# Moving dot products between tiles of a gates stage, and reordering the loads at the start of a down projection

## The edit

The number of dots behind each group was the same pattern (ten a tile) in all tiles until the 128 slots were used up. It becomes six in the first tile, ten in the next five, and eleven in the last seven. In the down stage three quarters of the residual's load are issued behind a wait for the second set's terms, three weight pieces are issued ahead of that wait, and the load of those terms waits for the stores of the first eight up blocks and not for all.

```diff
-    DOTS_AFTER = [1, 1, 1, 2, 1, 1, 1, 2]
+    DOTS_AFTER, DOTS_FIRST, DOTS_MORE = [1, 1, 1, 2, 1, 1, 1, 2], [0, 0, 1, 1, 1, 1, 1, 1], [1, 1, 2, 1, 1, 2, 1, 2]
+    dots_after = [DOTS_FIRST] + [DOTS_AFTER] * 5 + [DOTS_MORE] * (G_TILES - 6)
...
-                for _ in range(DOTS_AFTER[group % STEPS]):
+                for _ in range(dots_after[group // STEPS][group % STEPS]):
...
             for n in range(4):
+                if n == 1:
+                    sp.wait_ge(terms_loaded[1], 32)
                 sp.dma_start(y[:, 4 * n:4 * n + 4, :], rows("x2")[:, 4 * n:4 * n + 4, :]).then_inc(y_loaded[n], 16)
-                if n < AHEAD:
-                    core.load_piece(sp, (AT_DOWN + n) % RING, AT_DOWN + RING + n)
+                if n == 0:
+                    core.load_pieces(sp, AT_DOWN + RING, AT_DOWN + RING + AHEAD)
...
                     for parity in range(2):
                         act.wait_ge(sparse.gates_stored[parity], 16 * ((G_TILES + 1 - parity) // 2))
+                        act.wait_ge(up_blocks.stored[parity], 16 * VSET)
+                    load_terms(1)
+                    for parity in range(2):
                         act.wait_ge(up_blocks.stored[parity], 16 * (N_KEYS // 2))
-                    load_terms(1)
```

## The computation

```python
def block(args):
    xt, it, gt = args                                   # tokens, expert ids, gates
    u = jnp.take(u_tab, it, axis=0).astype(xt.dtype)
    vsel = jnp.take(v_tab, it, axis=0).astype(xt.dtype)
    a = jnp.einsum('td,tkd->tk', xt, u).astype(jnp.float32)
    c = (gt * jax.nn.gelu(a, approximate=False)).astype(xt.dtype)
    return jnp.einsum('tk,tkd->td', c, vsel)
...
x = x + peer(rmsnorm(x, g_ffn), ...)
y = rmsnorm(x, g_final)
```

## Where the time went without the edit

| | |
|---|---|
| median of 3 runs | 4914.31 us |
| profiled execution: its own time, its span | 4915.87 us, 4914.0 us |
| granted TensorE clock, mean | 0.993 |
| TensorE busy | 4833.8 us, 98% |
| VectorE, ScalarE, GpSimd busy | 66%, 30%, 58% |
| chain that ended last, TensorE's share | 93% |
| one weight load of a piece's matmul (24 a piece) | 188 ns |
| gathers of the up table, issue to landing | 6.0 to 14.3 us, median 8.4 |

### Its profile

How to read it: one execution, slowest core, us unless ns; L and a number is a source line. 1 busy time by engine, 2 the same in 40 slices (tenths; PEclk the granted TensorE clock), 3 DMA queues, 4 the chain that set the end, 5 groups by cost and what they waited for, 6 DMA issues and landing times.

```text
span 4914.0 us, 78844 instructions
## 1 busy us (share of the span) xinstructions
PE 4833.8 (98%) x32224; PEld 4723.9 (96%) x32224; DVE 3250.2 (66%) x4242; ACT 1498.2 (30%) x2899; POOL 2845.9 (58%) x1650
## 2 busy tenths in 40 slices
PE   8999999999999999999999999999999999999998
PEld 8999999999998879999999999999999999999998
DVE  5877777773423544217577777667666998888855
ACT  5333333332423432102211226666662000000001
POOL 7200000003333435555277879999997999999986
PEclk9999999999999999999999999999999999999999
DMA  7333333335343536523344448999998888888852
GB/s 271 117 129 128 129 127 127 122 130 149 108 150 128 202 137 220 194 87 128 125 145 141 142 154 322 337 337 337 335 336 298 303 313 307 305 313 305 316 185 105
DMA packets 343207, 1013.06 MB, mean 206 GB/s; under 512 B 39728, under 2 KB 132112, under 8 KB 307232
## 3 DMA queue, kind: packets, MB, share of 16 engines
q1 hardware_dynamic: 165776, 526.23, 31.7%
q0 software_dynamic: 36864, 268.45, 14.6%
q10 hardware_dynamic: 140208, 213.34, 12.2%
HBM read 882.26 MB, written 126.76 MB: 205 GB/s over the span
## 4 chain that ended last, share of the span: by engine, by line
PE 93%; DVE 4%; POOL 1%; DMA 1%; ACT 1%; issue 1%; ACTq 0%; POOLq 0%; DVEq 0%; SPq 0%
PE ps L248 22%; PE ps L252 21%; PE ps L250 21%; PE ps L761 7%; PE ps L762 7%; PE ps L760 7%; PE ps L2823 1%; PE ps L1153 1%; PE ps L1593 1%; PE ps L1170 1%; DMA ex_gate<-gate 0%; POOL w_lo L221 0%; DVE in_sums L681 0%; PE ps L1559 0%; PE ps L2516 0%
## 5 line engine op out<-in xcount | busy, mean ns | idle before, releaser
L218 POOL TENSOR_SCALAR w_hi<-w_raw 128x1024 fp32r<-128x1024 f32 x678 | 778.4, 1148 | 1903.5 <-PE ps L762 1079.7
L221 POOL TENSOR_TENSOR w_lo<-w_raw,w_hi 128x1024 fp32r<-128x1024 f32 x678 | 1711.7, 2525 | 56.6
L248 PE MATMUL ps<-h_hi,w_hi 128*128 128x416 f32 (+1 forms) x3552 | 1051.5, 330 | 1.0 <-ACT later_beside L410 1.0
L252 PE MATMUL ps<-h_hi,w_lo 128*128 128x416 f32 (+1 forms) x3552 | 1034.7, 326 | 0.0
L250 PE MATMUL ps<-h_lo,w_hi 128*128 128x416 f32 (+1 forms) x3552 | 1026.6, 323 | 0.0
L248 PE MATMUL ps<-ex_c_hi,w_hi 128*128 128x416 f32 x2048 | 718.0, 351 | 5.8 <-DVE ex_y L3123 4.0
L252 PE MATMUL ps<-ex_c_hi,w_lo 128*128 128x416 f32 x2048 | 717.3, 350 | 0.0
L250 PE MATMUL ps<-ex_c_lo,w_hi 128*128 128x416 f32 x2048 | 717.3, 350 | 0.0
L248 PEld LDWEIGHTS ps<-h_hi,w_hi 128*128 128x128 f32 x3552 | 623.2, 188 | 8.9 <-issue 4.8
L250 PEld LDWEIGHTS ps<-h_lo,w_hi 128*128 128x128 f32 x3552 | 622.6, 189 | 6.2
L252 PEld LDWEIGHTS ps<-h_hi,w_lo 128*128 128x128 f32 x3552 | 620.0, 188 | 2.5
(11 more groups left out here) (373 smaller groups left out, 9243.1 us busy)
## 6 DMA issues: line engine op xcount, KB each, us to landing
w_raw<-weights SPq DMA_DIRECT2D x906, 512.0 KB, 3.9
up<-up_out ACTq DMA_DIRECT2D x128, 208.0 KB, 6.4
gate<-g_sb_g ACTq DMA_DIRECT2D x13, 2048.0 KB, 13.7
proj<-rows_out ACTq DMA_DIRECT2D x97, 272.0 KB, 3.4
ex_up<-up ACTq DMA_DIRECT2D x16, 832.0 KB, 8.1
ex_gate<-gate ACTq DMA_DIRECT2D x16, 832.0 KB, 17.4
sp_first<-proj ACTq DMA_DIRECT2D x48, 272.0 KB, 3.5
sp_first<-up ACTq DMA_DIRECT2D x15, 832.0 KB, 7.6
```

The costliest lines, as they stand in the source:

```text
L218: pool.tensor_scalar(self.whi[:, to, :], self.raw[:, slot, :], 1.0, 1.0, ALU.mult, ALU.mult).then_inc(self.hi_done, 1)
L221: pool.tensor_tensor(self.wlo[:, to, :], self.raw[:, slot, :], self.whi[:, to, :].bitcast(F32), ALU.subtract).then_inc(self.split_done, 1)
L248: pe.matmul(acc, hi, x, start=first, stop=False)
L252: mm = pe.matmul(acc, lo, x, start=False, stop=last)
```

## Timing with the edit

The kernel now needs 4.0% more time.

The changed kernel takes 5103.68 us (median of 6 runs, 5095.96 to 5118.09) against 4912.77 us before: a ratio of 1.040, 95% interval 1.0386 to 1.0414, or 191 us more. The profiled execution took 5106.47 us, its span is 5104.5 us, the mean granted clock 0.982 (0.993 before).

A forecast was written before the change was run, and what follows sets the result against it. TensorE, busy 98% of the span, was taken to bound the kernel where the change acts. First tile +18, later late dots +55, vanished one-hot waits -7 gave +66 us: 4980 us, range 4940 to 5010.

The forecast's parts named there:

- That the split stands behind a late dot: GpSimd's loop, gates stage: gather of row s waits for dot s - 3, split behind it; first tile's TensorE wait about 9 us.
- That a tile of the next five loses TensorE's time at two dots only, 3.4 to 6.7 us each,: Tiles 1 to 5: twice a tile a late dot takes 12.0 us against 5.3 in hand; eleven cost 37 to 73 us.
- That a stalled TensorE loses only the wait: Gates stage: the sum counts TensorE's waits only, with no term for longer matmul time; not stated in the prediction.
- That the last tiles cost nothing once the shortage is made up: Gates stage, tiles 7 to 12: nothing in the sum; the last late dot counted is one in tile 6.
- That the down stage comes out at zero: Down stage: terms land earlier, but the residual's second quarter lands after TensorE wants it; about zero.
- The way to the other side: Splits run far enough ahead to hide every late dot, TensorE's listed waits vanish: 4903 us; chance of faster 0.07.

## Afterwards

### Why the prediction missed the size

The forecast was 4980 us (4940 to 5010), slower; the kernel took 5103.68 us. The direction held, and so did the half of the mechanism in which a dot comes late; the size was too small by a factor of nearly three: 66 us were forecast and 191 measured.

The main cause of the outcome: the change moves the dot products, which VectorE takes of the gathered rows, against the gathers, but leaves the gathers' pace where it was. A gather needs the buffer that a dot frees. In tiles 1 to 5 eight of a tile's ten gathers stand until a late dot has ended, the weight split that follows the gather on GpSimd stands with it, and TensorE behind the split (115.7 us of such waits in the whole stage, where there were none); in the last tiles the dots overtake the gathers instead, VectorE stands at rows that have not landed, and the one-hots that TensorE's products need come late (29.8 us of waits, from 6.6). With the pace moved by the same number of dots, and all else of the change kept, the kernel took 4917.31 us, 1.003 of the time before.

The sum of the forecast was 11 us for the first tile (18 of new waits less 7 that vanish), 55 for tiles 1 to 6 and nothing for tiles 7 to 12. The traces have 16.7, 130.5 and 51.3, less 8.0 outside the gates stage.

- **That the split stands behind a late dot** was right. GpSimd's waits on dots rose from 11.1 to 212.1 us, and TensorE waited 115.7 us on splits, where it had waited on none. The first tile's largest wait, put at about 9 us, was 8.41.
- **That a tile of the next five loses TensorE's time at two dots only, 3.4 to 6.7 us each,** is the first step that failed. The way from TensorE's product for a group through VectorE's one-hots and dot, the gather and the split to TensorE's piece was right (12.0 us forecast, 12.15 measured), and TensorE waited 2.17 and 2.98 us in it. But I took the other dots of the tile to come in time. In tile 3 eight gathers wait for their dots, and TensorE waits for the split behind each of them, eight waits of 1.0 to 3.0 us, 15.0 in all. In tiles 1 to 6 TensorE was idle for 89.3 us, where 37 to 73 had been put.
- **That a stalled TensorE loses only the wait** was not said, but the sum took it so. In tile 3 the granted clock was 0.92, against 1.00 in a whole tile of before, and the same matmuls took 68.4 us against 60.3. Over tiles 1 to 6 the longer matmul time is 41.2 us, for which the sum has no term.
- **That the last tiles cost nothing once the shortage is made up** was wrong. I looked at the dots' deadline on GpSimd and not at their earliest time on VectorE. Tiles 7 to 12 lost 51.3 us, 32.1 of them in the two tiles in which the dots are ahead of the old pattern. A kernel that is two dots ahead from its third tile on took 5106.09 us, with 148.9 us of TensorE's waits on one-hots and none on splits. The kernel before held a hint: VectorE already waited 158.9 us for rows to land, at no cost to TensorE. I did not ask how much room was left on that side.
- **That the down stage comes out at zero** was right, for the reason given: the factors of the second set land earlier, and the second quarter of the residual then holds VectorE for 11.30 us. That part of the change alone gave a time ratio of 0.9997 (0.9987 to 1.0006).
- **The way to the other side**, that splits run far enough ahead to hide every late dot, fell: TensorE waited for a split 48 times, from the first tile on.

### What to carry to other kernels

Where one engine's program order holds both a feed with a credit (a gather that needs a free buffer) and work that the bottleneck needs, the place of the consumer is bounded on two sides: late, it stalls the feeder and what is queued behind it; early, it stalls the consumer and what is queued behind that. Here four dots late through the stage cost 292 us and two early 198, so the consumer's pattern and the feeder's pace have to be moved by the same amount. When a wait appears on a way that closes on itself (here TensorE's product, one-hots, dot, gather, split, TensorE's next piece), check every round of it and not only those that look overdrawn, and add the lower clock of the engine that is made to wait: here 8 us of longer matmul time beside 15 us of waits in a tile.

### What the runs showed of the hardware

TensorE's clock fell for short stretches, though no wait in this tile was longer than 3.0 us. TensorE's timeline after, a piece that had waited 2.17 us, and then the granted clock of a part of it (PEclk, the third number from the end):

```profile
3187.05 0.43 PE L248 MATMUL ps<-h_hi,w_hi 128*128 128x416 f32 x1 [2.17 <-POOL w_lo L221]
...
3188.06 0.35 PE L252 MATMUL ps<-h_hi,w_lo 128*128 128x416 f32 x1
3188.25 0.48 PE L248 MATMUL ps<-h_hi,w_hi 128*128 128x416 f32 x1
3188.52 0.55 PE L250 MATMUL ps<-h_lo,w_hi 128*128 128x416 f32 x1
3188.87 0.55 PE L252 MATMUL ps<-h_hi,w_lo 128*128 128x416 f32 x1
...
3191.64 0.40 PE L250 MATMUL ps<-h_lo,w_hi 128*128 128x416 f32 x1
3191.88 0.35 PE L252 MATMUL ps<-h_hi,w_lo 128*128 128x416 f32 x1
```

```profile
3188.40:3191.70 3.30, 3.30 (x12) 3.14 (x11) 2.78 (x2) 3.30 (x10) 0.00 (x0) 0.50 0.82 334
```

The first matmuls after the wait start 0.19 us apart. Then, with TensorE at work, they start 0.35 us apart until about 3191.7, where the granted clock is 0.50 (1.2 GHz of 2.4), and then 0.19 us apart again. The slow stretch comes after the piece has begun and not at the wait itself. In a whole tile without waits, in the kernel before, the granted clock was 1.00. The Trainium skill's page "TensorE: Matmul & The Clock Gate" (What's actually happening) says that the lower of the two levels is the default and that activity releases it. The trace agrees in that the clock rises again while matmuls run. That the waits bring on the fall is argued from tiles of before that have no wait and no fall, and no run took it alone.

A one-hot on VectorE took 0.69 us with GpSimd idle (at 3188.92) and up to 2.9 us beside a split's low part: the one at 3184.92 took 2.53 us while GpSimd was at a low part from 3184.56 to 3186.90. The dot, whose second input lies in PSUM, took 2.27 to 2.29 us throughout. The Trainium skill's page "GPSIMD Engine Reference" (Specifications) says that GpSimd shares its SBUF interfaces with VectorE, with contention when an instruction of VectorE has two SBUF inputs. The one-hots have two and the dot has one, and the trace agrees.
